# A hybrid decoder step on eight cores: loads, table stores and rotary angles of the first mixer stage in another order

### What is the reference?

```python
def _trunk(x, pos, s5_re, s5_im, ret, hg, conv, p):
    for layer in range(DEPTH):                      # DEPTH = 2
        h = _rmsnorm(x, p['norm_mix'][layer])
        if layer % 2 == 0:
            y, r, im, st = _ab_mixer(h, pos, ...)    # S5 and retention
        else:
            y, st = _hgrn_mixer(h, ...)
        x = x + y.astype(x.dtype)
        h = _rmsnorm(x, p['norm_ffn'][layer])
        y, buf = _conv_ffn(h, ...)
        x = x + y.astype(x.dtype)
    x = _rmsnorm(x, p['norm_final'])

def _ab_mixer(h, pos, ...):
    z = (h @ w_in).astype(F32)
    u, q, k, v, g = jnp.split(z, cuts, axis=-1)
    y_s5, s_re, s_im = _s5(u, s_re0, s_im0, ...)     # scan, then GELU, then y*sigmoid(y@glu_w+glu_b)
    q = _rotary(q.reshape(bsz, l, RET_HEADS, RET_DK), pos)   # cos and sin of pos * inv
    k = _rotary(k.reshape(bsz, l, RET_HEADS, RET_DK), pos) * (RET_DK ** -0.5)
    o, ret_new = _retention(q, k, v, ret0)
    o = o * lax.rsqrt(jnp.mean(o * o, axis=-1, keepdims=True) + NORM_EPS)
    y_ret = jax.nn.silu(g) * o.reshape(bsz, l, RET_WIDTH)
    y = jnp.concatenate([y_s5, y_ret], axis=-1).astype(h.dtype) @ w_out
```

### Which lines change?

In segment 0 the first half of the input is waited for before the second M weight load is issued, the constants are loaded behind it, and the input of segment 1 is loaded after the projections of u and of the four query tiles instead of at the start. The sigmoid of the forget bounds moves from the start to the gate of segment 0. The seven S5 table stores are issued after the S5 outputs have been sent and fetched, and GpSimd's first five F loads wait for that fetch. For segments 1 and 3 the position load, the angle arithmetic and the sine and cosine are placed in the stage before, between `wait` and `glu`, and that stage's gate on ScalarE waits for the cosine; segment 2 keeps them where they were. The samples' S5 step is split: the state part stays, the output part (`s5y`) comes three retention units later, in other PSUM banks. Some interleaving weights change. The diff, complete:

```diff
@@ -228,8 +228,9 @@
 
 def ab_main(s):
 
-    p = [(("u", 0), 1), (("u", 1), 1), (("u", 2), 1), (("u", 3), 10)] + ([(("rope",), 6)] if s > 0 else []) + [(("qk", j), 2) for j in range(8)]
-    p += [(("col0",), 0), (("vg", 0), 2), (("sc", 0), 3)]
+    p = [(("u", 0), 1), (("u", 1), 1), (("u", 2), 1), (("u", 3), 10 if s == 2 else 2)]
+    p += ([(("rope",), 6), (("sincos",), 0)] if s == 2 else []) + [(("qk", j), 2) for j in range(8)]
+    p += [(("col0",), 0 if s == 0 else 4), (("vg", 0), 2), (("sc", 0), 3)]
     for t in range(NT):
         if t + 1 < len(ret_tiles(s)):
             p += [(("vg", t + 1), 4)]
@@ -249,7 +250,8 @@
         p += [(("ytr", NT - 1), 1), (("sy", 0), 5), (("sy", 1), 5)]
     p += [(("sy", 2), 5)] + ([(("ytr", NT - 1), 1)] if s > 0 else []) + [(("last",), 0), (("sy", 3), 5)]
     if s == SMP:
-        p += [(("s5s",), 6)] + [(("ru", i), 3) for i in range(NSS)] + [(("rend",), 8), (("ytr", NT), 4)]
+        ru = [(("ru", i), 3) for i in range(NSS)]
+        p += [(("s5s",), 4)] + ru[0:3] + [(("s5y",), 4)] + ru[3:] + [(("rend",), 8), (("ytr", NT), 4)]
     else:
         p += [(("wait",), 16)]
     p += [(("glu", b), 6) for b in range(2 if s == SMP else 1)]
@@ -329,6 +331,9 @@
                 nxt = MIXERS[n + 1]
                 at = [x for x, _ in main].index(m(("kv", 1, HC - 1) if stage == "c" else ("glu", 0)))
                 main[at:at] = [(("M", *nxt, ("xsq", k)), 0) for k in range(KT)]
+            if stage == "ab" and s in (0, 2):
+                at = [x for x, _ in main].index(m(("wait",)))
+                main[at + 1:at + 1] = [(("M", "ab", s + 1, (kind,)), 0) for kind in ("rope", "sincos")]
             tail = [m(("out", mo)) for mo in range(KT)]
             end = [m(("oss",))]
         else:
@@ -430,7 +435,9 @@
     elif kind == "sy":
         out += [(("sy", s, a[0], 0), X), (("sy", s, a[0], 1), P1)]
     elif kind == "s5s":
-        out += [(("s5v",), Y), (("s5y", 0), X), (("s5y", 1), Z)]
+        out += [(("s5v",), X)]
+    elif kind == "s5y":
+        out += [(("s5y", 0), Y), (("s5y", 1), P1)]
     elif kind == "ru":
         if a[0] % 4 == 0:
             out += [(("rq", "r", a[0] // 4), (Z, X)[a[0] // 4 % 2])]
@@ -1089,6 +1096,9 @@
         K.nc.sync.dma_start(out=K.L.T[16 * e:16 * e + 16, :, 0:16 * (e + 1)],
                             in_=K.L.KA[0:16].rearrange("p a b n -> p (a b) n")[:, :, 16 * (7 - e):128]).then_inc(K.D["t_in"](0, e), 16)
     K.sp.wait_ge(K.D["t_in"], 0, 7)
+
+
+def s5_store_sp(K):
     for name in S5_IN_TABLES + S5_OUT_TABLES:
         K.nc.sync.dma_start(out=K.tab_d[name], in_=K.L.tables[name]).then_inc(K.D["out_tab"](name), 16)
 
@@ -1122,6 +1132,10 @@
 
 
 def rope_sp(K, s):
+    if s == 1:
+        K.sp.wait_ge(K.S["s_sb"], 0, NT - 1, 1)
+    if s == 3:
+        K.sp.wait_ge(K.S["s_yps"], 2, NT - 1, 1)
     K.nc.sync.dma_start(out=K.L.posf[:, 0:SEGT], in_=K.cpos_d).then_inc(K.D["pos_in"](s, 0), 16)
     if s == SMP:
         K.nc.sync.dma_start(out=K.L.posi, in_=K.pos_d).then_inc(K.D["pos_in"](s, 1), 16)
@@ -1388,6 +1402,10 @@
                 ins = K.nc.tensor.matmul(bank(K, ("s5v",))[64 * g2:64 * g2 + 64, ri * 256 + j * 16:ri * 256 + (j + 1) * 16],
                                          lhsT=L.IT[ri][:, j, 64 * g2:64 * g2 + 64], rhs=L.Us[:, gcol(2 * j + g2), :], start=True, stop=True)
     ins.then_inc(S["ss_v"](), 1)
+
+
+def s5sy_pe(K):
+    S, L = K.S, K.L
     K.pe.wait_ge(S["ss_tt"], "b", 1)
     for g2 in range(2):
         rows = slice(64 * g2, 64 * g2 + 64)
@@ -1423,12 +1441,16 @@
     for ri in range(2):
         ins = v.tensor_tensor(out=w[2 + ri], in0=w[2 + ri], in1=bank(K, ("s5v",))[:, ri * 256:(ri + 1) * 256].rearrange("p (a b) -> p a b", a=16), op=A)
     ins.then_inc(S["ss_new"](), 1)
+
+
+def s5sy_dve(K):
+    v, V, S, L = K.nc.vector, K.dve, K.S, K.L
     dg = K.Dg[0:64].unsqueeze(2).broadcast_to([64, 32, 16])
     V.wait_ge(S["ss_yps"])
-    do(L.ysk[0:64], L.Us[0:64], dg, M, 6)
+    chained(V, S["ss_tt"], v.tensor_tensor(out=L.ysk[0:64], in0=L.Us[0:64], in1=dg, op=ALU.mult), 6)
     for g2 in range(2):
         y2 = L.ysk[0:64].rearrange("p (a b f) n -> p f a b n", b=2, f=4)[:, :, :, g2, :]
-        v.tensor_tensor(out=y2, in0=y2, in1=bank(K, ("s5y", g2))[0:64, 0:256].rearrange("p (f a n) -> p f a n", f=4, a=4), op=A).then_inc(S["ss_skip"](g2), 1)
+        v.tensor_tensor(out=y2, in0=y2, in1=bank(K, ("s5y", g2))[0:64, 0:256].rearrange("p (f a n) -> p f a n", f=4, a=4), op=ALU.add).then_inc(S["ss_skip"](g2), 1)
 
 
 def s5s_act(K):
@@ -1755,6 +1777,11 @@
 
 def glu_act(K, s, b):
     S, L = K.S, K.L
+    if s == 0:
+        K.act.wait_ge(S["ready"], "dlg")
+        K.nc.scalar.activation(out=K.homl, in_=K.nhoml, func=AF.Sigmoid).then_inc(S["oml"](), 1)
+    if s in (0, 2):
+        K.act.wait_ge(S["cos"], "rope", s + 1)
     glub = CL["glu_b"][0]
     for mo in range(4):
         K.act.wait_ge(S["g_ps"], s, b, mo)
@@ -1862,6 +1889,8 @@
         s5_y_pe(K, s, *a)
     if kind == "s5s":
         s5s_pe(K)
+    if kind == "s5y":
+        s5sy_pe(K)
     if kind == "ru":
         rets_unit_pe(K, *a)
     if kind == "rend":
@@ -1901,6 +1930,8 @@
             K.nc.scalar.activation(out=ab_norm_places(K, s)[0][:, k, c0:c0 + n], in_=norm_input(K, s, k)[:, c0:c0 + n], func=AF.Square).then_inc(
                 S["x_sq"](s, k, ci), 1)
     if kind == "xss":
+        if s == 0:
+            K.act.wait_ge(K.D["consts_in"])
         root_act(K, ("xss", s), s, ab_norm_places(K, s)[1], "x_ss", "x_rs")
     if kind == "u":
         j, = a
@@ -1911,7 +1942,7 @@
             if n1 < n:
                 K.nc.scalar.copy(out=L.uTs[:, :, j], in_=b[:, n1:n].rearrange("p (s t) -> p t s", t=4)).then_inc(S["a_us"](j), 1)
             K.nc.scalar.copy(out=L.uT[:, :, j, c0 // 8:(c0 + n1) // 8], in_=b[:, 0:n1].rearrange("p (c t) -> p t c", t=8)).then_inc(S["a_u"](s, j, ci), 1)
-    if kind == "rope" and s > 0:
+    if kind == "sincos":
         rope_act(K, s)
     if kind == "qk":
         j, = a
@@ -1938,7 +1969,7 @@
         ret_ytr_act(K, s, *a)
     if kind == "sy":
         s5_gelu_act(K, s, *a)
-    if kind == "s5s":
+    if kind == "s5y":
         s5s_act(K)
     if kind == "rend":
         ret_ss_act(K, SMP, NT, ("rtr", SMP, NT), NSMP)
@@ -1969,7 +2000,7 @@
         if s == 0 and k == KT - 1:
             rope_dve(K, s)
             s5_setup2_dve(K)
-    if kind == "rope" and s > 0:
+    if kind == "rope":
         rope_dve(K, s)
     if kind == "qk":
         j, = a
@@ -2018,14 +2049,19 @@
         s5_skip_dve(K, s, *a)
     if kind == "last":
         s5_last_dve(K, s)
-    if kind == "s5s":
+    if kind == "s5y":
         s5s_dve(K)
+        s5sy_dve(K)
     if kind == "ru":
         rets_unit_dve(K, *a)
     if kind == "rend":
         ret_ytok_dve(K, SMP, NT, ("rtr", SMP, NT), NSMP)
+    if kind == "xss" and s == 0:
+        consts_dve(K)
     if kind == "glu":
         glu_dve(K, s, *a)
+        if s == 0:
+            forget_dve(K)
     if kind == "out":
         out_dve(K, "ab", s, *a)
 
@@ -2049,8 +2085,9 @@
     if kind == "ru":
         for i in (0, 1) if a[0] == 0 else (a[0] + 1,):
             rets_unit_pool(K, i)
-    if s == 0 and kind == "yt" and a[0] == NT - 1:
+    if s == 0 and kind == "glu":
         wait_setup(K, K.pool)
+        K.pool.wait_ge(K.D["y_in0"], s)
         for n in range(F_RING):
             f_load_pool(K, n)
     if kind == "glu" and a[0] == (1 if s == SMP else 0):
@@ -2063,9 +2100,15 @@
     nc, S = K.nc, K.S
     if kind == "enter" and s > 0:
         fence(K, K.sp, ("ab", s))
+        if s == 2:
+            rope_sp(K, s)
+            K.sp.wait_ge(S["m_h"], "ab", s, KT - 1, 0)
+    if kind == "rope" and s != 2:
         rope_sp(K, s)
-        if s == 2:
-            K.sp.wait_ge(S["m_h"], "ab", s, KT - 1, 0)
+    if kind == "qk" and s == 0 and a[0] == 3:
+        K.sp.wait_ge(S["a_ps"], s, 7, 0)
+        for half in range(2):
+            load_x_sp(K, 1, half)
     if kind == "qk" and s == 2 and a[0] in (0, 7):
         s5_load_sp(K, *((S5_IN_TABLES, "dg_in") if a[0] == 0 else (S5_OUT_TABLES, "t_in")))
     if kind == "sv" and a[0] == 1 and s >= 2:
@@ -2084,6 +2127,8 @@
         s5_t_sp(K)
     if kind == "sy" and a[0] % 2 == 1:
         unshuffle_sp(K, s, a[0] // 2)
+    if kind == "wait" and s == 0:
+        s5_store_sp(K)
     if kind == "last" and s == NSEG - 1:
         K.sp.wait_ge(S["s_ca"], s, 5)
         nc.sync.dma_start(out=K.s5_p, in_=K.s5carry.rearrange("p a b -> p (a b)")).then_inc(K.D["out_s5p"](), 16)
@@ -2093,8 +2138,9 @@
         s5s_sp(K)
         for i in range(R_SLOTS):
             rets_load_sp(K, i)
+    if kind == "s5y":
+        s5s_out_sp(K)
         unshuffle_s_sp(K)
-        s5s_out_sp(K)
     if kind == "ru":
         i, = a
         if i > 0:
@@ -2136,6 +2182,8 @@
     L.s0 = [at(e0 + i * 512, [4, 128]) for i in range(R_SLOTS)]
     r0 = ar.cur
     L.cosT, L.sinT = ar.alloc([W0]), ar.alloc([W0])
+    if s == 3:
+        L.cosT, L.sinT = at(b0, [SEGT]), at(b0 + SEGT, [SEGT])
```

(35 more changed lines are left out.)

### Where does the old version spend its time?

One profiled execution on the slowest core, in us unless ns is written; L12 is line 12 of the kernel. 1 busy time (PEld: TensorE's weight loads), 2 busy tenths in 40 slices (PEclk: granted clock), 3 DMA queues, 4 the chain that ended last, 5 costly groups with the idle time before them and its releaser, 6 DMA issues.

```text
span 2409.3 us, 35616 instructions; the slowest of 8 cores (2394.2 to 2409.3 us)
## 1 busy us (share of the span) xinstructions
PE 1935.2 (80%) x10852; PEld 976.9 (41%) x10852; DVE 1324.5 (55%) x3181; ACT 987.7 (41%) x1891; POOL 466.1 (19%) x709
## 2 busy tenths in 40 slices
PE   4444779779898978788887778787898989888997
PEld 1222434325565644332254555333343444344343
DVE  6862655435546544455565563665545564556555
ACT  3332343225555543412345354342453455454422
POOL 1130012221212111233210220012112211222110
PEclk9756899799999999888998988898899999999999
DMA  8145546578565654577878557857676767675596
GB/s 176 28 73 124 102 73 113 117 155 132 95 109 97 103 99 79 91 165 167 155 141 196 95 88 143 149 113 129 114 131 100 123 102 123 108 124 97 113 146 122
DMA packets 161320, 283.83 MB, mean 118 GB/s; under 512 B 44000, under 2 KB 99424, under 8 KB 159584
## 3 DMA queue, kind: packets, MB, share of 16 engines
q0 software_dynamic: 59328, 211.84, 54.4%
q1 hardware_dynamic: 101808, 69.71, 10.2%
HBM read 461.01 MB, written 31.72 MB: 205 GB/s over the span
## 4 chain that ended last, share of the span: by engine, by line
PE 51%; DVE 17%; ACT 12%; issue 10%; DMA 6%; SPq 2%; DVEq 1%; ACTq 0%; POOL 0%; POOLq 0%
PE ps L629 16%; PE ps L642 12%; PE ps L2243 6%; PE ps L1789 4%; PE ps L2255 3%; ACT arena L686 2%; DMA arena<-cpos 2%; PE ps L1466 2%; DVE arena L765 1%; PE ps L2441 1%; SPq L1187 1%; PE ps L2440 1%; ACT L692 1%; DVE arena L1234 1%; DVE arena L745 1%
## 5 line engine op out<-in xcount | busy, mean ns | idle before, releaser
L629 PE MATMUL ps<-arena 128*128 128x512 bf16 (+1 forms) x3520 | 735.5, 362 | 72.6 <-DVE arena L745 41.4
L629 PEld LDWEIGHTS ps<-arena 128*128 128x128 bf16 x3520 | 344.8, 102 | 380.0 <-issue 138.6
L642 PE MATMUL ps<-arena 128*128 128x512 bf16 (+1 forms) x1760 | 340.7, 350 | 9.3 <-DVE arena L745 6.3
L686 ACT ACTIVATE arena<-ps,consts_sb 128x512 f32<-128x512 f32 (+1 forms) x220 | 156.4, 711 | 422.3 <-PE ps L629 305.8
L2243 PE MATMUL ps<-arena 128*128 128x512 bf16 (+1 forms) x960 | 200.6, 360 | 73.6 <-ACT arena L2692 30.0
L642 PEld LDWEIGHTS ps<-arena 128*128 128x128 bf16 x1760 | 170.6, 100 | 154.0 <-issue 25.6
L552 POOL DMA_DIRECT2D arena<-wgu x176 | 96.5, 549 | 596.2 <-PE ps L629 428.6
L765 DVE SCALAR_TENSOR_TENSOR arena<-ps,consts_sb,arena 128x511 f32<-128x511 f32 x132 | 98.7, 747 | 199.4 <-ACT arena L686 199.1
L745 DVE TENSOR_TENSOR arena<-arena,ps 128x512 bf16<-128x512 f32 (+1 forms) x220 | 126.4, 590 | 115.9 <-ACT arena L692 83.1
L754 DVE TENSOR_TENSOR x<-x,ps 128x512 f32<-128x512 f32 (+1 forms) x160 | 93.9, 592 | 167.7 <-PE ps L642 167.5
L2243 PEld LDWEIGHTS ps<-arena 128*128 128x128 bf16 x960 | 95.0, 102 | 167.5 <-issue 97.0
(11 more groups left out here) (253 smaller groups left out, 2719.0 us busy)
## 6 DMA issues: line engine op xcount, KB each, us to landing
arena<-wgu POOLq DMA_DIRECT2D x176, 512.0 KB, 6.5
arena<-wd POOLq DMA_DIRECT2D x80, 512.0 KB, 6.5
arena<-wc POOLq DMA_DIRECT2D x64, 512.0 KB, 6.4
arena<-wab POOLq DMA_DIRECT2D x40, 512.0 KB, 8.0
arena<-wo POOLq DMA_DIRECT2D x32, 512.0 KB, 7.0
x<-xp SPq DMA_DIRECT2D x8, 1024.0 KB, 25.8
arena<-hg SPq DMA_DIRECT2D x32, 256.0 KB, 7.7
hg_s<-arena SPq DMA_DIRECT2D x32, 256.0 KB, 5.6
```

The costliest lines, as they stand in the source:

```text
L629: ins = mm(bank(K, use)[:, 0:n], lhsT=w[:, 0 if kind == "G" else 1, k, :], rhs=F.hF[:, k, c0:c0 + n], start=k == 0, stop=k == KT - 1)
L642: ins = mm(bank(K, use)[:, 0:n], lhsT=w, rhs=F.actT[:, j, c0:c0 + n], start=j == 0, stop=j == FH - 1)
L686: nc.scalar.activation(out=cb[:, c0:c0 + n], in_=b[:, 0:n], func=AF.Identity, bias=K.consts[:, cbo + f:cbo + f + 1], scale=K.consts[:, cw2 ...
```

### How long did it take before?

| what | value |
|---|---|
| three timed runs | 2588.39, 2398.78, 2614.05 us (median 2588.39) |
| the profiled execution, its own time | 2410.85 us |
| span of its slowest core (cores 2394.2 to 2409.3) | 2409.3 us |
| mean granted TensorE clock by core | 0.902 to 0.909 |
| PE, DVE, ACT, POOL busy | 1935.2, 1324.5, 987.7, 466.1 us |
| chain that ended last, by engine | PE 51%, DVE 17%, ACT 12%, issue 10%, DMA 6%, SPq 2% |

### Faster or slower?

The kernel now needs 0.82% more time.

The changed kernel is slower: 2424.9 us (median of 7 runs) against 2411.47 us; the ratio of the undisturbed runs is 1.0082, 95% interval [1.0052, 1.0112], about 20 us. The forecast was 2391 us, 2368 to 2418 us. Rows are of the slowest core of an execution unless a core is named: core 0 before, core 6 in the changed kernel.

What follows compares the result with a forecast made beforehand. The prediction took the kernel as TensorE-bound nearly everywhere, but PE as idle behind transfers or angle arithmetic where the change acts; -6 + 20 - 11 - 10 - 5 = -12 us from about 2403 gave 2391 us, range 2368 to 2418.

Steps and rivals of the forecast that it cites:

- The head: Start of segment 0: with constants, weight loads and segment 1's input held back, the input's second half lands about 6 us sooner.
- The fetch of the S5 outputs: End of segment 0's first stage: freed of the tables in SyncE's queue, the fetch ends near 199, 12 us sooner.
- The stall at segment 0's gate: Segment 1's position load waits behind the tables; gate near 237 instead of 214, output projection near 249 instead of 228: +20 us.
- Segment 1's angles: Segment 1's projections no longer wait for angles, where PE was busy 1.21 of 12 us: -11 us.
- Segment 3's angles: Segment 3 no longer waits for angles, where PE was busy 0.34 of 10 us; its load has an empty queue: -10 us.
- The samples' S5 step: PE idles nearly 10 us at the samples' step; half counted, as the following retention units are load-bound: -5 us.
- The way to the other side: Tables and five weight loads hold the position load 45 us; segments 1 and 3's waits only move to earlier gates: about 2425 us.

### Why was the prediction wrong?

The main cause of the slowdown: segment 1's position load was put behind the seven table stores in SyncE's queue, and segment 0's gate, which has no MLP work beside it, was made to wait for the cosine that comes of it. The wait for the load is 28.80 us in the changed kernel; with the load issued ahead of the stores, and nothing else changed, it is 5.58 us, and the kernel takes 2393.79 us instead of 2421.72 us, ratio to before 0.9941 [0.9918, 0.9965] instead of 1.0082 [1.0052, 1.0112]. The 28 us are more than the whole loss. But this stall was in the forecast, at its right size; the forecast failed because the gains that were to pay for it were mis-sized, the one of segment 3's early angles above all, which turned out a loss.

The steps of the forecast one by one. "The gap" is the difference to the kernel before in the mean of the eight cores of the profiled executions.

- **The head, 6 us sooner: right.** The wait for the input is 13.86 us instead of 19.16 us, and the first store of u comes 6.6 us sooner.
- **The fetch of the S5 outputs 12 us sooner: too small, without effect.** It comes 23.9 us sooner, 17.3 us beyond the head's gain, but what follows waits for the cosine.
- **The stall at segment 0's gate, +20 us: right, and it is the main cause.** Forecast were the gate near 237 and the output projection near 249; they came at 234.80 and 246.20. With the head's gain the forecast was +14 us at the start of segment 1, and +14.1 us were measured. The Trainium skill (DMA: Bandwidth & Descriptors, Queues, rings and completion order) says that each DMA engine consumes the descriptors of one queue in ring order. By that rule the load is taken up behind the stores; the trace agrees, as the stores had all landed by about 214.5 us and the two position loads landed behind them, at about 219.3 and 224.6. The run that issued them first put them ahead of five weight loads as well, so how much of the 28.80 us is the stores' alone is not isolated.
- **Segment 1's angles, -11 us: right in place, wrong in size.** The wait of 10.79 us for the angles has gone, and the gap shrinks by 9.5 us up to the next fetch, but most of that is something else. With segment 1's angles put back into segment 1 (2399.79 us), PE stood for them again, for 9.70 us, and the gap still shrank by 7.0 us; so the early angles gave 2.5 us there. Where they are early, PE waits longer for an MLP weight before the samples' step: 5.54 to 9.76 us on all eight cores, against 2.89 to 4.29 us on four cores with the angles put back. What gave the 7.0 us was not isolated.
- **Segment 3's angles, -10 us: wrong, and the largest miss.** The step took all of an idle stretch of the slowest core as gain and counted in its sum no wait that the moved work would bring. The idle time was 10.68 us on that core only, 6.27 us on one other and 3.13 us on six. And with sine and cosine ahead of segment 2's gate on ScalarE, the gate's products ahead of an MLP add on VectorE, and that add holding the PSUM bank that TensorE wants, the wait at that gate grew from 4.34 us on most cores to 10.87 us or more on all. With segment 3's angles put back into segment 3 the kernel takes 2412.03 us, ratio 1.0024 [0.999, 1.0059], so they cost about 10 us instead of giving 10; the two ratios' intervals overlap a little, and in the mean of the cores the profiled executions differ by 10.8 us. The gap grows by 8.9 us at the gate with them and by 1.4 us without; in segment 3 it grows by 4.2 us with them and shrinks by 1.6 us without. The mechanism of this second part was not isolated.
- **The samples' S5 step, -5 us: not shown.** PE stood 13.50 us there, and stands 14.09 us now; as the trace reads, the wait for the samples' state was hiding one for the retention states, loaded right behind it in the same queue. With the split undone the kernel takes 2415.62 us, ratio 1.0038 [1.0026, 1.0051]: faster, not slower. Of the difference 5.4 us were there before the samples' step began, so most of it probably belongs to the other interleaving of the MLP rather than to the split; this was read from the trace and no run isolates it.
- **What the sum left out.** The stretch of segment 2 up to its fetch got 6.8 us shorter, though its angles weren't moved; the diff gives the unit of the S5 start a weight of 4 there. This was not tried by itself. With the 7.0 us of segment 1 it makes nearly 14 us of gain for which the forecast had no term: luck, without which it would have missed by more.

Where the gap opens and closes in the changed kernel, beside the forecast:

| stretch | forecast | measured gap |
|---|---|---|
| head, to the first store of u | -6 us | -6.6 us |
| segment 0, to segment 1's first store of u | +20 us | +20.7 us |
| segment 1, to its fetch | -11 us | -9.5 us |
| to segment 2's first store of u, with the samples' step | -5 us | -3.1 us |
| segment 2, to its fetch | 0 | -6.8 us |
| segment 2's gate, to segment 3's first store of u | 0 | +8.9 us |
| segment 3, to its fetch | -10 us | +4.2 us |
| the rest | 0 | -0.6 us |
| sum | -12 us | +7.2 us |

The slowest cores of the same two executions differ by 10.9 us, and the ratio of the timed runs says 20; the profiled execution of before, 2410.85 us, lies at the upper end of that kernel's runs (2398.78 to 2411.47 us). The way to the other side that was named in the forecast, at 2425 us, came near the measured time partly by luck: a wait did move to the gate, for segment 3's angles, but the load took 28.80 us and not 45, and segment 1's wait for its angles went away.

### What carries over to other kernels?

A load that is issued early is only early if nothing long stands ahead of it in its queue: before moving one, add up what is queued before it and ask what will wait for it. Idle time in a trace is a gain only if the work that is moved away doesn't stand ahead of a busier wait elsewhere; follow the engine's order at the new place down to the PSUM bank that TensorE needs. Read an idle stretch on all cores before pricing it, as the slowest core's can be three times the others'. And put each moved piece back by itself: a stretch can get shorter for another reason. And where a wait goes, look for the next one behind it: two loads of one queue that are needed one after the other hide each other's wait.

### What was not expected of the hardware?

The samples' position load, 8 KB, took 28.80 us behind 4,224 KB of stores and beside the weight loads, and 5.58 us ahead of both; the prompt's, 256 KB and issued just before it, took 24.9 and 5.1 us. With segment 1's angles put back, a weight load of 512 KB took 27.61 us behind five others and beside the same stores, where the median of its kind was 7.0 us in the kernel before.
